# Diagonal and two widest levels of a chunkwise recurrence, taken out of PSUM in whole 128-column layout instead of packed strips

**Trace summary.** How to read it: one execution, slowest core, us unless ns; L and a number is a source line. 1 busy time by engine, 2 the same in 40 slices (tenths; PEclk the granted TensorE clock), 3 DMA queues, 4 the chain that set the end, 5 groups by cost and what they waited for, 6 DMA issues and landing times.

```text
span 1115.1 us, 25037 instructions
## 1 busy us (share of the span) xinstructions
PE 1077.2 (97%) x10956; PEld 1013.4 (91%) x10956; DVE 685.7 (61%) x1001; ACT 480.1 (43%) x765; POOL 52.2 (5%) x78
## 2 busy tenths in 40 slices
PE   4999999999999999999999998789999999999998
PEld 4999999999999999999999877689999999988886
DVE  4246543566533756345755376799999999844544
ACT  4252244532435432446234444654444444533532
POOL 6000000100001000011000101000000000000000
PEclk9999999999999999999999998999999999999999
DMA  6522232522224522235222083032424242322212
GB/s 166 147 77 69 67 86 85 163 78 67 70 66 133 152 59 77 68 98 168 62 75 77 30 266 83 9 106 77 114 77 114 76 115 76 114 95 90 81 57 85
DMA packets 138620, 105.20 MB, mean 94 GB/s; under 512 B 3968, under 2 KB 123776, under 8 KB 138512
## 3 DMA queue, kind: packets, MB, share of 16 engines
q1 hardware_dynamic: 133648, 85.78, 26.9%
q0 software_dynamic: 4864, 17.83, 5.2%
HBM read 91.79 MB, written 11.80 MB: 93 GB/s over the span
## 4 chain that ended last, share of the span: by engine, by line
PE 91%; DVE 4%; ACT 1%; DVEq 1%; ACTq 1%; issue 0%; POOL 0%; DMA 0%; POOLq 0%
PE ps L253 43%; PE ps L1662 19%; PE ps L1684 13%; PE ps L342 4%; PE ps L934 2%; PE ps L988 2%; PE ps L965 1%; PE ps L955 1%; PE ps L911 1%; PE ps L967 1%; PE ps L972 1%; PE ps L948 1%; PE ps L981 1%; PE ps L974 1%; PE ps L930 0%
## 5 line engine op out<-in xcount | busy, mean ns | idle before, releaser
L253 PE MATMUL ps<-x_hi,w_lo_t 128*128 128x288 f32 x1168 | 256.6, 301 | 4.5 <-DVE w_lo_t L243 4.5
L253 PE MATMUL ps<-x_hi,w_hi_t 128*128 128x288 f32 x1168 | 250.5, 296 | 0.0
L253 PE MATMUL ps<-x_lo,w_hi_t 128*128 128x288 f32 x1168 | 250.5, 296 | 0.0
L239 ACT ACTIVATE w_hi_t<-w_raw_t 128x1024 fp32r<-128x1024 f32 x73 | 77.2, 1058 | 334.0 <-PE ps L253 322.2
L243 DVE TENSOR_TENSOR w_lo_t<-w_raw_t,w_hi_t 128x1024 fp32r<-128x1024 f32 x75 | 91.7, 1222 | 187.1 <-ACT w_hi_t L239 187.1
L253 PEld LDWEIGHTS ps<-x_hi,w_lo_t 128*128 128x128 f32 x1168 | 187.4, 189 | 9.5 <-DVE w_lo_t L243 4.6
L253 PEld LDWEIGHTS ps<-x_lo,w_hi_t 128*128 128x128 f32 x1168 | 188.7, 189 | 0.0
L253 PEld LDWEIGHTS ps<-x_hi,w_hi_t 128*128 128x128 f32 x1168 | 188.7, 189 | 0.0
L1662 PE MATMUL ps<-x_hi,w_lo_t 128*128 128x288 f32 x264 | 78.7, 298 | 5.6 <-issue 4.2
L1662 PE MATMUL ps<-x_lo,w_hi_t 128*128 128x288 f32 x264 | 78.4, 297 | 0.0
L1662 PE MATMUL ps<-x_hi,w_hi_t 128*128 128x288 f32 x264 | 78.3, 297 | 0.0
(11 more groups left out here) (282 smaller groups left out, 2126.5 us busy)
## 6 DMA issues: line engine op xcount, KB each, us to landing
w_raw_t<-in_w_in_dram SPq DMA_DIRECT2D x73, 512.0 KB, 3.6
merged<-in_w_ffn_in_dram SPq DMA_DIRECT2D x22, 512.0 KB, 5.1
w_raw_t<-in_w_ffn_in_dram SPq DMA_DIRECT2D x22, 512.0 KB, 4.5
w_raw_t<-in_w_ffn_out_dram SPq DMA_DIRECT2D x22, 512.0 KB, 3.6
h_t<-in_x_prompt_dram SPq DMA_DIRECT2D x8, 512.0 KB, 6.2
h_t<-in_state_gla_dram POOLq DMA_DIRECT2D x4, 1024.0 KB, 6.1
h_t<-in_state_hgrn_dram POOLq DMA_DIRECT2D x8, 512.0 KB, 8.2
out_dram<-h_t POOLq DMA_DIRECT2D x4, 1024.0 KB, 5.3
```

Of the source, the lines that this page charges most:

```text
L239: nc.scalar.activation(w_hi_t[:, u % NSPL, 0:nk, :], w_raw_t[:, u % NRAW, 0:nk, :], ACT.Copy).then_inc(w_hi, 1)
L253: m = nc.tensor.matmul(out[:, q, :], w[:, u % NSPL, k, :], x(k, q), start=first and i == 0, stop=last and i == len(todo) - 1)
```

**Timings so far.**

| what | value |
|---|---|
| time, median of 3 runs | 1115.96 us (1115.02 to 1116.85) |
| the profiled execution's own time | 1116.85 us |
| its span | 1115.1 us |
| mean granted TensorE clock | 0.991 of full |
| TensorE, VectorE, ScalarE busy | 1077.2, 685.7, 480.1 us |
| projection units (L253), columns of 288 | 3504 matmuls, some 300 ns from start to end of one |

**Task.**

```
def step(S, inp):                      # chunkwise, exact
    b = jnp.cumsum(gc, axis=2)
    o_inter = einsum('bhtk,bhkv->bhtv', qc * exp(b), S)
    decay = where(causal, exp(b_t - b_s), 0)
    scores = einsum('bhtk,bhsk,bhtsk->bhts', qc, kc, decay)
    o = o_inter + einsum('bhts,bhsv->bhtv', scores, vc)
    S_new = exp(b_last) * S + einsum('bhsk,bhsv->bhkv', kc * exp(b_last - b), vc)
```

**Change tried.** The diagonal step becomes three steps: diag0 and diag1 with six score matrices each in their full 128 columns, diag2 with the three sample matrices. VectorE takes each with one predicated copy (mask: the identity), where before it made six on 32 partitions. Level 5 and level 6 lose the placement of odd matrices on the other partitions; level 6 has one matmul with 64 stationary columns where it had two with 32, and the copies take all 12 matrices at once.

```diff
-NOW = {2: ["decay"], 6: ["diag"], 7: ["level0", "v0"], ...
+NOW = {2: ["decay"], 6: ["diag0", "diag1", "diag2"], 7: ["level0", "v0"], ...
@@ VectorE, level_take
             if L >= 32:
                 for t in range(0, C, 2 * L):
-                    for up in (0, 1):
-                        ins = dve.tensor_copy(Am[t:t + L, up:3 * NC:2, t + L:t + 2 * L],
-                                              s[t + up * L:t + up * L + L, 0:3 * NC // 2 * L].rearrange("p (h r) -> p h r", r=L))
+                    ins = dve.tensor_copy(Am[t:t + L, :, t + L:t + 2 * L],
+                                          s[t:t + L, 0:3 * NC * C // 2].rearrange("p (h r) -> p h r", r=C // 2)[:, :, t // 2:t // 2 + L])
@@ VectorE, diagonal
-        def diagonal(j):
+        def diagonal(j, i):
-            s = step(j, "diag")
+            s = step(j, f"diag{i}")
             one = ident[:, :].bitcast(I32).rearrange("p (o t) -> p o t", o=1)
-            for t in range(0, C, STRIP):
-                strip = slice(t, t + STRIP)
-                got = s[strip, 0:3 * NT * STRIP].rearrange("p (h t) -> p h t", t=STRIP)
-                if t < TS:
-                    dve.copy_predicated(As[strip, :, strip], one[strip, :, strip].broadcast_to([STRIP, 3, STRIP]), got[:, 3 * NC:3 * NT, :])
-                ins = dve.copy_predicated(Am[strip, :, strip], one[strip, :, strip].broadcast_to([STRIP, 3 * NC, STRIP]), got[:, 0:3 * NC, :])
-            freed(ins, j, "diag")
+            if i < 2:
+                ins = dve.copy_predicated(Am[:, 6 * i:6 * i + 6, :], one.broadcast_to([P, 6, C]),
+                                          s[:, 0:6 * C].rearrange("p (h t) -> p h t", t=C))
+            else:
+                ins = dve.copy_predicated(As[:, :, :], one[0:TS, :, 0:TS].broadcast_to([TS, 3, TS]),
+                                          s[0:TS, 0:3 * TS].rearrange("p (h t) -> p h t", t=TS))
+            freed(ins, j, f"diag{i}")
@@ VectorE, slot 7
-                    diagonal(j)
+                    for i in range(3):
+                        diagonal(j, i)
@@ TensorE, do_step
-            elif name == "diag":
-                pe.wait_ge(qk_in, j + 1)
-                for a in range(3 * NT):
-                    c, h = divmod(a, 3)
-                    for t in range(0, tok(c), STRIP):
+            elif name[:4] == "diag":
+                i = int(name[4:])
+                if i == 0:
+                    pe.wait_ge(qk_in, j + 1)
+                for a in range(6 if i < 2 else 3):
+                    c, h = divmod(6 * i + a, 3)
+                    width = C if i < 2 else TS
+                    for t in range(0, width, STRIP):
                         cols = slice(c * C + t, c * C + t + STRIP)
-                        m = nc.tensor.matmul(s[t:t + STRIP, a * STRIP:(a + 1) * STRIP], K[:, h, cols], Q[:, h, cols], start=True, stop=True)
+                        m = nc.tensor.matmul(s[t:t + STRIP, a * width + t:a * width + t + STRIP], K[:, h, cols], Q[:, h, cols], start=True, stop=True)
@@ TensorE, levels
                     if L >= 32:
-                        o, up = a // 2 * L, (a % 2) * L
                         for t in range(0, C, 2 * L):
-                            for e in range(t, t + L, STRIP):
-                                m = nc.tensor.matmul(s[up + e:up + e + STRIP, o:o + L], K[:, h, c * C + e:c * C + e + STRIP],
-                                                     Q[:, h, c * C + t + L:c * C + t + 2 * L], start=True, stop=True)
+                            m = nc.tensor.matmul(s[t:t + L, o + t // 2:o + t // 2 + L], K[:, h, c * C + t:c * C + t + L],
+                                                 Q[:, h, c * C + t + L:c * C + t + 2 * L], start=True, stop=True)
```

More of the change, by code:

```diff
@@ L105 @@
 NRAW, NSPL = 2, 3
-NOW = {2: ["decay"], 6: ["diag"], 7: ["level0", "v0"], 8: ["level1", "v1"], 9: ["level2", "v2"],
+NOW = {2: ["decay"], 6: ["diag0", "diag1", "diag2"], 7: ["level0", "v0"], 8: ["level1", "v1"], 9: ["level2", "v2"],
        10: ["level3", "v3"], 11: ["level4"], 12: ["level5"], 13: ["level6"], 14: ["kt0", "kt1"], 15: ["ds0", "ds1"],
```

**Outcome.** Run time went up by 1.8%.

The changed kernel takes **1136.11 us** (median, 1133.91 to 1137.42), the kernel before 1115.49 in the same comparison: a ratio of 1.0181, 95% interval 1.0160 to 1.0204, so 20.6 us slower. The forecast was 1133.0, range 1127 to 1138. The profiled execution took 1134.5 us (span 1132.7), 17.65 more than the profiled one of before, and is near the lower end of the changed kernel's runs.

What follows compares the result with a forecast made beforehand. TensorE, busy for 97% of the span, was taken to bound the kernel. Slot wait 10.7, levels 3.9 and clock 2.4 sum to 17.0 us on the profiled 1116.85; adjusted to the median, the forecast was 1133.0 us, range 1127 to 1138.

Steps and rivals of the forecast that it cites:

- TensorE bounds the groups, and what it loses there reaches the end: In the four head groups, every nanosecond TensorE gains or loses in a small step should reach the kernel's end.
- The rival of absorption: Idle times after the groups, 11.5 us together, swallow the delay; the kernel ends at 1116 as before; chance 0.03.
- The wait for diag0's slot: In the diagonal, TensorE waits before diag2 until VectorE has copied diag0 out: +2.7 us a group, +10.7 in all.
- Level 5: Level 5's 48 records run on two strips at a time instead of four: +0.3 us a group.
- Level 6: Level 6's 24 records all use the same two strips and queue: 1.48 us instead of 0.81, +0.67 a group.
- The clock: TensorE's new 2.5 us gaps halve the granted clock in two of four groups, at 1.2 us each: +2.4 us.
- The same waits, no fall of the clock: Rival: the slot wait and levels 5 and 6 cost as forecast, the clock stays full: 1130.6 us; chance 0.33.
- the third rival: Wide copy costs 1.92 us (+3.7), level 5's strips don't overlap (+2.6), or four clock falls: 1136 to 1142; chance 0.12.
- all four gaps drop the clock: Part of the third rival: the clock falls in all four groups' diagonal gaps, within 1136 to 1142 us.
- Fewer matmuls are cheaper: Rival: time goes by records, level 6 gains 0.35 us a group: 1125.3, or 1127.7 with clock falls; chance 0.08.

Runs made afterwards that it cites:

- levels alone: The changed kernel's levels 5 and 6 with the one-step diagonal of the kernel before: 1119.66 us, ratio 1.0040.
- the wait alone: Three diagonal steps with 16 unread matmuls ahead of diag2, levels 5 and 6 as in the kernel before: 1125.85 us, ratio 1.0093.
- The kernel with two steps: Wide diagonal copies in two steps, samples sharing diag0's slot, levels 5 and 6 as in the kernel before: 1115.44 us, ratio 1.0003.
- kept busy: The changed kernel with 16 unread matmuls put on TensorE ahead of diag2 in each group: 1130.70 us, ratio 1.0139.
- the diagonal alone: Three diagonal steps as in the changed kernel, levels 5 and 6 as in the kernel before: 1129.57 us, ratio 1.0130.

**Why the prediction was right, and where it missed.**

- **TensorE bounds the groups, and what it loses there reaches the end.** Shown: levels alone 4.4 us (interval 3.0 to 5.9) for 4 x 1.05, the wait alone 10.6 (8.5 to 12.3) for 4 x 2.65. The rival of absorption falls.
- **The wait for diag0's slot**, +2.7 a group: measured 2.65, the copy at 1.0 us and not 1.92, the wake 0.04 (83.69 to 83.73). The kernel with two steps shows that the layout itself costs nothing.
- **Level 5**, +0.3: 0.32. **Level 6**, +0.67: 0.73. Right in size, and right in cause as to the place of the output. Level 5 has (0.88 - 0.11) / 48 = 16 ns a record, between the 14 and the 18.6 that were weighed, so a strip takes 32 ns and not the 37 that four strips at 9.3 give. One reading behind level 6 was too simple: I gave 57 ns to streaming 64 columns. With 64 stationary columns a record takes about as long when it streams 32.
- **The clock** was the term that was mis-sized: +2.4 forecast, 5.4 measured (changed kernel less kept busy; 5.2 when each is taken against the kernel before beside it). I took two falls of four at 1.2. A fall costs 1.5 in the profile, where three of four gaps had one, and 5.4 is three and a half of them. The number two had no reason of its own: the gap was taken to lie between one of 2.04 us that left the clock at full and one of 3.44 that did not. One reading of the row was wrong for this case: from the gap of 3.44 us I took that the clock falls some 2.5 us into a gap, and here it stood at full through every gap and fell 0.7 to 1.1 us after its end. Nor does a gap's length alone decide in this range: of the eight gaps of 2.40 us in the profiles of the changed kernel and of the diagonal alone five were followed by a fall, of four gaps of 1.99 us two, of four of 1.16 us none. What else decides stays open.
- **"The same waits, no fall of the clock"**, 1130.6, is what the kept-busy kernel measures, 1130.7. As a forecast of the change it was wrong. The measured 1136.1 lies instead where the third rival began, 1136 to 1142, with "all four gaps drop the clock" as its part that nearly came. (Its figure for level 5, +2.6, comes out as 2.4: 4 x (1.45 - 0.86), the 0.86 being 0.56 with the 0.3 already counted.)
- **"Fewer matmuls are cheaper"** is refuted twice: level 6 with half the records took 1.54 us instead of 0.81, and half as many records in levels 0 to 4 cost 14 us.
- The sum: +17.0 was forecast and +20.6 measured. The wait is 0.1 under its term, the levels 0.5 over (4.4 for 3.9), the clock 3.0 over. The range to 1138 held the result although the clock was more than twice its term.

**What to carry to other kernels.**

Before an edit splits a step that rotates through a few buffers, write down which earlier copy each part must wait for, and what else its engine has in the queue behind it: here a wait for one 1 us copy held up a whole unit for 2.65 us, because the copying engine had other work first. A tidy layout that shortens the work of an engine nobody waits for was worth nothing here; small matmuls were cheap only while their outputs were spread over all 128 partitions. And a short wait of TensorE can cost more than its length, so look at the granted clock behind each new gap and, to price it, fill the gap with matmuls that nobody reads.

**What was not expected of the hardware.**

- A gap of 1.99 us, with full work on both sides, halved the clock for 3.4 us in two of four groups (some 1.5 us lost each time), and the same gap in the other two did not. A gap of 1.16 us did not in any of four. The fall came after the gap, with TensorE at work again. Sixteen matmuls a group that nobody reads made the kernel 5.4 us faster than the same kernel without them.
- A float32 record with 64 stationary columns occupied its half of the output partitions for 59 to 62 ns whether it streams 32 or 64 columns, while one with 32 stationary columns had its strip for 58 ns when it streamed 64 columns and for 37 when it streamed 32 (four strips in use, one start every 14.6 and every 9.3 ns).
